# Attention scores with shared keys: query heads stacked as rounded part over remainder

## The edit

The keys are held as a rounded tile n_kh (written by ScalarE's `k_doubled` with no further instruction) and a remainder n_kl, which VectorE's new `key_low(m)` subtracts in four operations of 64 x 512. For each head of a pair e, a stack n_qs[:, e % 4, par, :] holds the rounded 64 query features over their remainder, on 128 partitions. GpSimd's new `query_parts(e)` rounds the pair twice, once into each head's half, and subtracts; SyncE's new `stack_low(e)` moves the remainders to the other half by two DMAs between SBUF tiles. `scores` runs two rounded products of 128 rows, with n_kh and n_kl, for each head in place of one FP32 product of 64 rows: rounded queries and remainders meet rounded keys and key remainders in one contraction. p0 is dropped, and ScalarE waits for a later evacuation instead. SyncE's refills of units 100 to 131 are written out one by one, before those of 100 to 119.

```diff
+        QUERY_ROW = (4, 16, 28, 40, 56, 76)
...
-        n_kk = at("n_kk", [P, 2, NSA_KV, T], F32, o_kh)
-        n_k = [[n_kk[:, c, g, :] for g in range(NSA_KV)] for c in range(2)]
+        n_kh = at("n_kh", [P, 2, NSA_KV, T], F32R, o_kh)
+        n_kl = at("n_kl", [P, 2, NSA_KV, T], F32R, o_kl)
...
+        n_ql = at("n_ql", [P, 8, T], F32R, o_XH)
+        n_qs = at("n_qs", [P, 4, 2, T], F32R, o_XL)
...
+            def stack_low(e):
+                if e:
+                    sp.wait_ge(s_stacked, 32 * e)
+                sp.wait_ge(ns["qparts"], 2 * e + 2)
+                for par in range(2):
+                    r, other = slice(DH * par, DH * (par + 1)), slice(DH * (1 - par), DH * (2 - par))
+                    sp.dma_start(n_qs[other, e % 4, par, :].bitcast(F32), n_ql[r, e, :].bitcast(F32)).then_inc(s_stacked, 16)
...
-            for u in range(kv_round * RING, q_round * RING):
+            for u in range(kv_round * RING, o_round * RING):
                 refill(u)
-            refill_rounds(q_round, rounds)
+                if u == START["nsa_q"] + 7:
+                    stack_low(0)
+                if u == START["nsa_o"] + RING - 1:
+                    for e in range(1, 8):
+                        stack_low(e)
+            refill_rounds(o_round, rounds)
...
+            def query_parts(e):
+                pool.wait_ge(ns["rope"], 4 + e + 1)
+                if e >= 4:
+                    pool.wait_ge(ns["s"], 12 * (e - 3))
+                nc.gpsimd.tensor_copy(n_qs[:, e % 4, 1, :], n_q[:, e, :])
+                nc.gpsimd.tensor_copy(n_qs[:, e % 4, 0, :], n_q[:, e, :]).then_inc(ns["qparts"], 1)
+                pool.wait_ge(ns["qparts"], 2 * e + 1)
+                nc.gpsimd.tensor_tensor(n_ql[:, e, :], n_q[:, e, :], n_qs[:, e % 4, 0, :].bitcast(F32), ALU.subtract)\
+                    .then_inc(ns["qparts"], 1)
...
                     for m in range(POOL_ROWS, NSA_ROWS):
+                        if m in QUERY_ROW:
+                            query_parts(2 + QUERY_ROW.index(m))
                         weigh(m)
                 split(u)
+                if u in (START["nsa_q"] + 5, START["nsa_q"] + 7):
+                    query_parts((u - START["nsa_q"] - 5) // 2)
...
                     if q % 12 == 0:
-                        pe.wait_ge(ns["rope"], 4 + e + 1)
+                        pe.wait_ge(s_stacked, 32 * (e + 1))
...
-                        nc.tensor.matmul(o, n_q[r, e, i * P:S], n_kk[r, side, e // 2, 0:S], start=True, stop=False)
+                        queries = n_qs[:, e % 4, par, i * P:S]
+                        nc.tensor.matmul(o, queries, n_kh[:, side, e // 2, 0:S], start=True, stop=False)
+                        nc.tensor.matmul(o, queries, n_kl[:, side, e // 2, 0:S], start=False, stop=False)
...
                         pe.wait_ge(ns["kd"], 4)
+                        pe.wait_ge(ns["kl"], 4)
...
-                            ins = nc.scalar.activation(n_k[m // 2][2 * (m % 2) + e][to, :], n_rot[m % 2][r, :], ACT.Copy)
+                            ins = nc.scalar.activation(n_kh[to, m // 2, 2 * (m % 2) + e, :], n_rot[m % 2][r, :], ACT.Copy)
...
-                act.wait_ge(ns["p0"], 1)
+                act.wait_ge(ns["evac"], U_NSA_KV)
...
-                    act.wait_ge(ns["rope"], 4 + e - 1) if e >= 2 else act.wait_ge(ns["kd"], e + 3)
+                    act.wait_ge(ns["rope"], 4 + e - 1) if e >= 2 else act.wait_ge(ns["kl"], e + 3)
...
+                def key_low(m):
+                    dve.wait_ge(ns["kd"], m + 1)
+                    for e, r in enumerate(halves):
+                        g = 2 * (m % 2) + e
+                        for to in halves:
+                            ins = V.tensor_tensor(n_kl[to, m // 2, g, :], n_rot[m % 2][r, :], n_kh[r, m // 2, g, :].bitcast(F32),
+                                                  ALU.subtract)
+                    ins.then_inc(ns["kl"], 1)
...
                 evac(7)
+                key_low(0)
...
                 evac(8)
+                key_low(1)
...
                 evac(11)
+                key_low(2)
+                key_low(3)
```

More of the change, by code:

```diff
@@ L416, in build @@
             "xh2", "xl2", "kd", "evac", "yh", "yl", "rot", "rope", "vT", "vc", "hid", "kvc", "kvcc", "gT",
-            "gate", "p0", "cs", "csub", "cmax", "ce", "p", "s", "mx", "exp", "w", "t", "tc", "pT", "pTc", "pv", "oh", "o", "rc", "tcd")}
+            "gate", "cs", "csub", "cmax", "ce", "p", "s", "mx", "exp", "w", "t", "tc", "pT", "pTc", "pv", "oh", "o", "rc", "tcd",
+            "kl", "qparts")}
+        s_stacked = sem("nsa_query_stack_in")
         hs = {n: sem("hyb_" + n) for n in (
@@ L464, in _ @@
             rounds = UNITS // RING
-            kv_round, q_round = (START["kv"] + 4) // RING, -(-START["nsa_q"] // RING)
+            kv_round, o_round = (START["kv"] + 4) // RING, -(-(START["nsa_o"] + RING) // RING)
             def refill(u):
@@ L941, in scores @@
                     if q % 12 == 0:
-                        pe.wait_ge(ns["rope"], 4 + e + 1)
+                        pe.wait_ge(s_stacked, 32 * (e + 1))
                     side = slice(cs[0], cs[-1] + 1)
                     for par in range(2):
-                        r = slice(DH * par, DH * (par + 1))
                         o = bank[ring[(q + par) % 4]][:, 0:len(cs) * S].rearrange("p (c s) -> p c s", s=S)
-                        nc.tensor.matmul(o, n_q[r, e, i * P:S], n_kk[r, side, e // 2, 0:S], start=True, stop=False)
+                        queries = n_qs[:, e % 4, par, i * P:S]
+                        nc.tensor.matmul(o, queries, n_kh[:, side, e // 2, 0:S], start=True, stop=False)
+                        nc.tensor.matmul(o, queries, n_kl[:, side, e // 2, 0:S], start=False, stop=False)
                     for par in range(2):
@@ L1474, in k_swap @@
                         act.wait_ge(ns["kd"], m - 1)
+                        act.wait_ge(ns["kl"], m - 1)
                     half_swap(n_rot[m % 2], n_raw[:, t % 2, :], ns["rot"])
@@ L2166, in nsa @@
                 evac(7)
+                key_low(0)
                 mixed_low(5)
                 V.memset(n_kc[:, :, :, :], 0.0)
-                V.memset(n_bd[:, :, :, :], 0.0).then_inc(ns["p0"], 1)
+                V.memset(n_bd[:, :, :, :], 0.0)
                 evac(8)
+                key_low(1)
                 mixed_low(6)
```

## The program it belongs to

```python
k_cmp, v_cmp = compress_blocks(kv[0], ...), compress_blocks(kv[1], ...)
k_sel, k_win = rope(kv[2], pos), rope(kv[4], pos)      # v_sel = kv[3], v_win = kv[5]
q_rot = rope(q, pos)
p_sel = masked_softmax(einsum('bkgqd,bkqmd->bkgqm', q_rot, ks) * scale, ...)   # selected blocks
p_win = masked_softmax(einsum('bkgqd,bknd->bkgqn', q_rot, kw) * scale, ...)    # window of 512
o = gates[0] * o_cmp + gates[1] * o_sel + gates[2] * o_win
return o @ w_o
```

## The kernel as it stood

| | |
|---|---|
| Time, median of 3 runs | 2813.29 us (2812.91 to 2813.4) |
| Span of the profiled execution | 2810.2 us; its own time is the span and some us around it |
| TensorE busy | 2791.2 us, 99% |
| GpSimd busy | 2045.0 us, 73% |
| VectorE busy | 1325.6 us, 47% |
| ScalarE busy | 816.3 us, 29% |
| DMA | 86 GB/s over the span |

### Its profile

How to read it: one execution, slowest core, us unless ns; L and a number is a source line. 1 busy time by engine, 2 the same in 40 slices (tenths; PEclk the granted TensorE clock), 3 DMA queues, 4 the chain that set the end, 5 groups by cost and what they waited for, 6 DMA issues and landing times.

```text
span 2810.2 us, 39309 instructions
## 1 busy us (share of the span) xinstructions
PE 2791.2 (99%) x14380; PEld 2253.4 (80%) x14380; DVE 1325.6 (47%) x1878; ACT 816.3 (29%) x1470; POOL 2045.0 (73%) x2353
## 2 busy tenths in 40 slices
PE   9999999999999999999999999999999999999999
PEld 7888888888766888888877788888887777888887
DVE  4945666044675566604764553321074545432201
ACT  3242222024575222202444422110043444211101
POOL 7958988778654899877845587777785456877774
PEclk9999999999999999999999999999999999999999
DMA  4213323323100333322221233323332222333322
GB/s 154 77 54 105 97 96 94 95 96 128 61 2 8 98 97 97 97 96 91 83 68 61 68 98 98 97 96 93 96 97 70 65 66 77 98 97 95 94 96 96
DMA packets 66507, 242.59 MB, mean 86 GB/s; under 512 B 7504, under 2 KB 7632, under 8 KB 66384
## 3 DMA queue, kind: packets, MB, share of 16 engines
q1 hardware_dynamic: 66384, 240.95, 27.1%
HBM read 238.82 MB, written 2.10 MB: 86 GB/s over the span
## 4 chain that ended last, share of the span: by engine, by line
PE 95%; DVE 2%; ACT 2%; issue 1%; DMA 0%; POOL 0%; SPq 0%; DVEq 0%; ACTq 0%
PE bank L546 28%; PE bank L548 28%; PE bank L547 28%; PE bank L1023 1%; PE bank L947 1%; PE bank L1204 1%; PE bank L1120 1%; PE bank L965 1%; PE bank L1163 1%; PE bank L1176 1%; PE bank L1101 1%; ACT n_P L1555 0%; PE bank L602 0%; PE bank L951 0%; PE bank L1091 0%
## 5 line engine op out<-in xcount | busy, mean ns | idle before, releaser
L505 POOL TENSOR_TENSOR w_lo<-w_raw,w_hi 128x256 fp32r<-128x256 f32 x1780 | 1479.1, 862 | 45.6 <-ACT w_hi L1463 10.6
L546 PE MATMUL bank<-XH,w_hi 128*128 128x512 f32 x2416 | 955.4, 395 | 2.2 <-DVE X L2509 1.6
L548 PE MATMUL bank<-XH,w_lo 128*128 128x512 f32 x2416 | 941.2, 390 | 0.0
L547 PE MATMUL bank<-XL,w_hi 128*128 128x512 f32 x2416 | 940.7, 389 | 0.0
L502 POOL CAST w_hi<-w_raw 128x1024 fp32r<-128x1024 f32 x437 | 486.6, 1114 | 618.0 <-DMA w_raw<-weights_dram 617.4
L546 PEld LDWEIGHTS bank<-XH,w_hi 128*128 128x128 f32 x2416 | 453.6, 188 | 103.1 <-issue 9.3
L548 PEld LDWEIGHTS bank<-XH,w_lo 128*128 128x128 f32 x2416 | 453.4, 188 | 96.3
L547 PEld LDWEIGHTS bank<-XL,w_hi 128*128 128x128 f32 x2416 | 453.8, 188 | 93.4 <-issue 2.6
L1822 DVE TENSOR_TENSOR X<-X,bank 128x512 f32<-128x512 f32 x63 | 43.1, 684 | 511.6 <-PE bank L548 511.3
L548 PE MATMUL bank<-hid_h,w_lo 128*128 (+1 forms) x704 | 273.9, 389 | 0.0
L546 PE MATMUL bank<-hid_h,w_hi 128*128 (+1 forms) x704 | 273.9, 389 | 0.0
(11 more groups left out here) (368 smaller groups left out, 3297.3 us busy)
## 6 DMA issues: line engine op xcount, KB each, us to landing
w_raw<-weights_dram SPq DMA_DIRECT2D x445, 512.0 KB, 3.5
x_tok<-x_dram SPq DMA_DIRECT2D x4, 512.0 KB, 5.4
out_dram<-y_tok SPq DMA_DIRECT2D x4, 512.0 KB, 4.1
const_sb<-consts_dram SPq DMA_DIRECT2D x1, 834.0 KB, 11.8
par_sb<-params_dram SPq DMA_DIRECT2D x1, 665.0 KB, 10.3
masks_in<-masks_dram SPq DMA_DIRECT2D x1, 640.0 KB, 12.9
w_raw<-weights_dram SPq DMA_DIRECT2D x2, 256.0 KB, 6.5
y_gain<-gain_out_dram SPq DMA_DIRECT2D x1, 512.0 KB, 4.5
```

The costliest lines, as they stand in the source:

```text
L505: ins = nc.gpsimd.tensor_tensor(w_lo[s][:, rows, :], w_raw[s][:, rows, :], w_hi[s][:, rows, :].bitcast(F32), ALU.subtract)
L546: nc.tensor.matmul(out_ap, w_hi[slot][:, j, :], xh, start=start, stop=False)
L547: nc.tensor.matmul(out_ap, w_hi[slot][:, j, :], xl, start=False, stop=False)
L548: return nc.tensor.matmul(out_ap, w_lo[slot][:, j, :], xh, start=False, stop=stop)
```

## A guess before measuring

TensorE, holding 95% of the span, was taken as the bound. Scores -1.0, remainders +3.8 and stacks +1.0 sum to +3.8 us; with the 2810.2 us span and 3.1 around it, 2817.1 us, range 2809 to 2821.

## On the chip

Change in run time: +0.18%.

The changed kernel takes 2817.92 us, the median of 21 runs, and the kernel before 2812.89 us beside it: a ratio of 1.0018, with an interval of 1.0012 to 1.0024. It was forecast at 2817.1, as no change on the slow side. The loss is clear of the scatter, it is 5.0 us in the medians, and it stays inside the 0.2% that the prediction took as its bound. One run of each kernel lay far above all others (4733.0 and 3989.3 us) and is left out of the ratio.

The account below looks back on a forecast made before the run.

Parts of the forecast that it names:

- Remainders of the keys, +3.8 us: Key and value tiles: VectorE's 16 subtractions each take 0.45 us from GpSimd, 7.2 in all; 3.8 us reaches TensorE.
- the pause's 2.45: Key and value tiles: GpSimd's 2.45 us pause for ScalarE at 684.60, claimed to absorb that much of its delay.
- the 1.0 to spare: Before the first query tile: GpSimd's split was claimed ready 1.0 us before TensorE needs it, absorbing that much delay.
- What is late next is every tile after: After the first query tile: the 3.8 us delay carries on, since the query tiles are bound by TensorE itself.
- Scores, -1.0 us: Score rows on TensorE: 32 wide pairs save 0.03 us each with the new products; narrow pairs count nothing.
- The bound of 3.7 us for the narrow pairs: Score rows: 384-column pairs could save at most 16 x 0.23 = 3.7 us, none counted because TensorE would wait longer.
- Stacks, +1.0 us: Score rows: GpSimd's query stacks, 2.6 us each, mostly cost nothing; rows 16 and 40 lose 0.5 us each.
- One of the prediction's signs of being wrong: Score rows: transposes waiting for weighings behind the stacks would show the forecast wrong; no size given.
- (1): Key and value tiles: 64-row subtractions don't hold GpSimd up and cost nothing; 2813.3 us, chance 0.20.
- (2): Score rows: the narrow pairs' saving counts too and nothing is lost; -4.7 us, 2808.6 us, chance 0.06.
- (3): Score rows: stacks take GpSimd too long; at 4.0 us each they cost 7.2, 2823.3 us; decides from 3.3; chance 0.20.
- (4): Score rows: full-height weight loads aren't hidden behind the products; 35 us more, 2848 us, chance 0.02.

Follow-up runs that it names:

- e2_half_low: Changed kernel, but VectorE subtracts each key's remainder only on its own partitions (8 subtractions, not 16) and ScalarE copies it across: 2812.99 us, ratio 1.0002 to the kernel before.
- e10_filled: Changed kernel plus three unused FP32 products of constants, one inside the last compression unit, two ahead of the first query tile: 2815.77 us, ratio 1.0013 to the kernel before.
- e5_all_fp32: Changed kernel with remainders, stacks and DMAs kept, but each head's two rounded products put back to one 64-row FP32 product: 2818.72 us, ratio 1.0019 to the kernel before.
- e9_narrow_fp32: Changed kernel with only the 384-column pairs put back to one 64-row FP32 product per head: 2817.72 us, ratio 1.0021 to the kernel before.
- e7_rows_moved: Changed kernel with stacks made ahead of rows 13, 25, 37, 49, 73 instead of 16, 28, 40, 56, 76: 2817.1 us, ratio 1.0016 to the kernel before.

## Review

### Why the prediction held, by its steps

**Remainders of the keys, +3.8 us: right in size and place.** 0.45 us of GpSimd for each of 16, on 64 partitions as on 128, and 4.1 us at the first query tile. The way to it was drawn too simply. The sum took GpSimd's 7.2 us, the pause's 2.45 and the 1.0 to spare as one account; in fact only the early half can use the pause, and the early waits also move the pause's end, through TensorE, VectorE and ScalarE. The trace's own sum is: the pause ends 1.6 us late (685.75 against 684.60, and 0.4 for the earlier start of this execution), the eight subtractions 2.7 longer, the cast 0.5, half of the next four 0.3, less 1.0 to spare, 4.1 us. That two ways lead to nearly the same number is in part luck: they part in e2_half_low, where the simple account gives 0.2 us and the trace 1.9.

**The step that was missing: the clock.** "What is late next is every tile after" had no price for TensorE's own speed. It is 1.7 us in the first query tile, shown by e10_filled, and nearly all of the 1.8 us by which this execution's 5.6 exceed the sum's 3.8 (the medians' 5.0 exceed it by 1.2). The 3.1 us that the forecast adds to the span are 1.8 in every run here that has both numbers; the rest is the profiled execution being faster than the median, and it doesn't move the forecast difference.

**Scores, -1.0 us: right.** 0.7 to 0.9 us by e5_all_fp32, none of it in the narrow pairs by e9_narrow_fp32. (The bound of 3.7 us for the narrow pairs takes 0.23 us each, where the prediction's own 1.94 less 1.73 gives 0.21, or 3.4.) The overlap rule that speaks against it (the Trainium skill, "TensorE: Matmul & The Clock Gate", Part 3, "The mechanism", under "What overlaps and what doesn't") isn't borne out here as it is worded: two products with full-height loads start 0.23 us apart. The same section also lets a load go ahead into a background weight buffer; no run here tells whether that is what happens.

**Stacks, +1.0 us: right within 0.3.** With the stacks and the old products (e5_all_fp32) the rows take 0.7 us more than before, and in the changed kernel 0.9 less 0.15 is 0.75. It lies in the two turns that were named: the turn of rows 12 to 23 is 0.15 us longer than before, that of rows 36 to 47 0.4 longer, and each of the others some 0.1 shorter. In the second of these the stacks' place causes it: with the stacks moved (e7_rows_moved) that turn gains 0.1 like the others. The turn of rows 12 to 23 is then still 0.07 us longer, and what holds it wasn't tried. One of the prediction's signs of being wrong did show here, transposes that wait for weighings: 1.9 us in five waits, where the kernel before has 0.3 in one.

**The rivals.** (1), subtractions that don't hold GpSimd up, fell with the 1171 ns. (2), the narrow pairs' saving, fell with e9_narrow_fp32. (3), stacks that are too long, didn't come about, since the stack takes 2.5 us; at 3.3 us, from where it was to decide, its price is even higher than it had it (0.75 + 3.7 = 4.5 us for the stacks where it gave 6 x 0.5 = 3.0). (4), weight loads that aren't hidden, fell with the spacing of 0.23 us.

**What stays open.** Why the clock falls behind the wait inside the compression unit, after a run of 130-column products, and not behind the 0.96 us ahead of a query tile in e2_half_low, was not tried. Nor is it known whether it falls in every execution: each stage number is from one, and from 10 to 20 us the clock was full in some executions and low in others.

### What to carry to other kernels

Look at what the other engine pays: VectorE had room for these subtractions, and GpSimd, which TensorE was waiting for, had not. Moving eight of them some 13 us later, halving the other eight and moving half of those by nine, gave back the 5.7 us that they cost up to the end of the first query tile, more than the faster products could have given (4.7 us at most, by the prediction). And where a delay is to be absorbed by a pause, ask who ends the pause, and whether the delay reaches that engine as well.

### What the runs showed of the hardware

A wait of TensorE of 0.70 us, between products of 130 columns, was followed by 7 us at the lower clock level (0.71 and 0.95 in two windows of ten), which cost 1.7 us in the first query tile; products without a use in the wait's place kept the clock at 1.00 and saved it. A wait of 0.96 us ahead of a query tile (e2_half_low) was not followed by it. VectorE's operations with two SBUF operands on 64 partitions slowed GpSimd's subtractions of 128 x 256 from 0.74 to 1.17 us, as those on 128 did (1.19).
